# First loads cut to the half of the tokens and of the adaLN columns that the first matrix product reads

**Profiler page.** How to read it: one execution, slowest core, us unless ns; L and a number is a source line. 1 busy time by engine, 2 the same in 40 slices (tenths; PEclk the granted TensorE clock), 3 DMA queues, 4 the chain that set the end, 5 groups by cost and what they waited for, 6 DMA issues and landing times. The chain is left out here.

```text
span 2282.8 us, 32664 instructions
## 1 busy us (share of the span) xinstructions
PE 2205.8 (97%) x11267; PEld 1853.5 (81%) x11267; DVE 1550.5 (68%) x2218; ACT 849.4 (37%) x1540; POOL 1526.0 (67%) x1384
## 2 busy tenths in 40 slices
PE   5999999999999999999999999899999999999998
PEld 3788889888888888888777878787888888888887
DVE  3864666668796499977999978778886344443434
ACT  3331112223221589863343358824321322222223
POOL 2655555845995677767889854386887866666652
PEclk8999999999999999999999999999999999999999
DMA  9445445614457666634333375353533111111242
GB/s 358 126 130 177 122 137 175 199 42 152 138 189 216 200 165 164 161 140 161 89 129 116 130 194 160 98 215 93 202 103 92 58 47 54 56 56 56 65 175 92
DMA packets 187250, 310.14 MB, mean 136 GB/s; under 512 B 25741, under 2 KB 74569, under 8 KB 185937
## 3 DMA queue, kind: packets, MB, share of 16 engines
q1 hardware_dynamic: 149104, 217.24, 32.6%
q10 hardware_dynamic: 37984, 90.82, 10.9%
HBM read 249.24 MB, written 58.75 MB: 135 GB/s over the span
## 5 line engine op out<-in xcount | busy, mean ns | idle before, releaser
L1461 PE MATMUL PS<-HXH,WH 128*128 128x512 f32 x1664 | 656.2, 394 | 20.1 <-DVE HXL L2982 4.7
L1462 PE MATMUL PS<-HXL,WH 128*128 128x512 f32 x1664 | 649.5, 390 | 0.0
L1463 PE MATMUL PS<-HXH,WL 128*128 128x512 f32 x1664 | 649.1, 390 | 0.0
L1258 POOL TENSOR_TENSOR WL<-RAW,WH 128x512 fp32r<-128x512 f32 x400 | 566.5, 1416 | 33.4
L1255 POOL TENSOR_SCALAR WH<-RAW 128x512 fp32r<-128x512 f32 x400 | 320.6, 801 | 390.1 <-PE PS L1463 213.2
L1461 PEld LDWEIGHTS PS<-HXH,WH 128*128 128x128 f32 x1664 | 313.3, 188 | 93.7 <-DVE HXL L2982 4.7
L1463 PEld LDWEIGHTS PS<-HXH,WL 128*128 128x128 f32 x1664 | 313.2, 188 | 66.2
L1462 PEld LDWEIGHTS PS<-HXL,WH 128*128 128x128 f32 x1664 | 313.4, 188 | 65.2 <-issue 1.9
L3289 DVE TENSOR_TENSOR Y<-PS,Y 128x1024 f32<-128x1024 f32 x56 | 68.4, 1223 | 100.0 <-PE PS L1463 100.0
L1461 PE MATMUL PS<-AHH,WH 128*128 128x512 f32 x320 | 124.9, 390 | 0.8 <-ACT Y L2519 0.4
L1463 PE MATMUL PS<-AHH,WL 128*128 128x512 f32 x320 | 124.6, 389 | 0.0
(11 more groups left out here) (432 smaller groups left out, 4825.7 us busy)
## 6 DMA issues: line engine op xcount, KB each, us to landing
RAW<-in_ada_w SPq DMA_DIRECT2D x160, 256.0 KB, 2.8
RAW<-in_w_in_ab SPq DMA_DIRECT2D x88, 256.0 KB, 2.7
RAW<-in_w_in SPq DMA_DIRECT2D x56, 256.0 KB, 2.7
RAW<-in_w_ffn_in SPq DMA_DIRECT2D x112, 128.0 KB, 2.1
RAW<-in_w_ffn_out SPq DMA_DIRECT2D x54, 256.0 KB, 3.5
XR<-XX ACTq DMA_DIRECT2D x3, 4096.0 KB, 14.2
XX<-XR ACTq DMA_DIRECT2D x3, 4096.0 KB, 13.0
RAW<-in_w_in_c SPq DMA_DIRECT2D x40, 256.0 KB, 2.6
```

Source lines behind the costliest of these rows:

```text
L1258: g.tensor_tensor(WL[:, sw, 0:m], raw_of(n)[:, 0:m], WH[:, sw, 0:m].bitcast(F32), ALU.subtract).then_inc(gpsimd_done, 1)
L1461: mm(out, wh, xh, start=first, stop=False, **kw)
L1462: mm(out, wh, xl, start=False, stop=False, **kw)
L1463: return mm(out, wl, xh, start=False, stop=last, **kw)
```

**Old kernel.**

- Time, median of 3 (lowest to highest): 2291.17 us (2290.03 to 2291.45)
- The profiled execution: its own time: 2284.56 us
- its span in the profile: 2282.8 us
- mean granted TensorE clock: 0.992
- TensorE busy: 2205.8 us (97%)
- VectorE, GpSimd, ScalarE busy: 1550.5, 1526.0, 849.4 us
- HBM traffic: 249.24 MB read, 58.75 MB written

**Task.**

```python
shift, scale, gate = adaln(c[:, None, :], ada_w[layer], ada_b[layer])   # silu(c) @ w + b, split in 3
shift_c, scale_c, gate_c = adaln(c_ctx, ada_w[layer], ada_b[layer])
h = rms_norm(x, norm_g[layer]) * (1.0 + scale) + shift
...
z = h @ w_in                                                            # u, v, g_a, x_b, g_b
```

**Modification.**

`x` is loaded in halves: tokens 0 to 511 at once, the others behind the first four weight tiles. The adaLN weights are loaded in halves by columns: for shift and scale together, first the columns of slices 0 to 3 (4 MB in all), later those of slices 4 to 7. The squares of `h0` are summed by ScalarE over the rows of the untransposed half, and their root's reciprocal is spread by four transposes, in place of eight squares, seven additions and a matmul on the transposed half. The other half's transposes, the second half of shift and scale, and the context's transposes are put between the matmuls of the first product, at fixed places (`mids`: after slice and bank). Weight tiles 4 to 7 now wait for the second half's adaLN matmuls. The context's copy to HBM has a semaphore of its own.

```diff
+    ev("xload", "xload")
+    for i in range(4):
+        ev("tx", ("tx", i), i=i)
     ev("params", "params")
-    for k in range(KT):
-        ev("tx", ("tx", k), k=k)
-    ev("sum", ("sum", 0, "h0"), n=0, part="h0")
-    ev("ada", ("ada", 0), v=0)
-    ev("txc", "txc")
-    ev("stat", ("stat", 0, "h0"), n=0, part="h0")
-    ev("adac", ("adac", 0), v=0)
-    ev("ada", ("ada", 1), v=1)
-    ev("adac", ("adac", 1), v=1)
+    ev("rst0", "rst0")
+    ev("ada", ("ada", 0), half=0)
+    ev("adac", ("adac", 0), half=0)
+    ev("apply", ("apply", 0, "h0", 0), n=0, part="h0", ks=range(0, 4))
+    for i in range(2):
+        ev("tx1post", ("tx1", i), i=i)
     ev("spill", ("spill", 0), n=0)
-    ev("apply", ("apply", 0, "h0"), n=0, part="h0")
+    ev("adarow", ("ada", 1), half=1)
+    ev("adacpost", ("adac", 1), half=1)
+    ev("apply", ("apply", 0, "h0", 1), n=0, part="h0", ks=range(4, KT))
+    ev("txcpost", "txc")
...
-    lin(("xb", "h0"), "ab", "xb", "h0", w, last=True, turn=True)
+    lin(("xb", "h0"), "ab", "xb", "h0", w, last=True, turn=True,
+        mids={(0, 3): [("tx1", 0)], (1, 1): [("tx1", 1)], (2, 1): [("ada", 1)], (2, 3): [("adac", 1)], (4, 3): ["txc"]})
...
-        XRAW = at("XRAW", [10, D], F32, HREG)
+        XRAW, CRAW = at("XRAW", [8, D], F32, HREG), at("CRAW", [2, D], F32, HREG + 73728)
...
-        EARLY = [at("EARLY0", [16, HALF], F32, WREG), at("EARLY1", [16, HALF], F32, HREG + 40960)]
+        EARLY = [[[at(f"EARLY{v}{i}{q}", [4, HALF], F32, o_) for q, o_ in enumerate(at_)] for i, at_ in enumerate(of_v)]
+                 for v, of_v in enumerate((((WREG, WREG + 16384), (WREG + 8192, WREG + 24576)),
+                                           ((HREG + 49152, HREG + 57344), (HREG + 40960, HREG + 65536))))]
...
-            for v in range(2):
-                if v:
-                    sp.dma_start(XRAW[:, 8:10, :], a["ctx"].rearrange("b (t p) d -> p (b t) d", p=P)).then_inc(ctx_loaded, 16)
-                    did(ctx_loaded, "ctx", by=16)
-                for i in range(16):
-                    m, k, n2 = a["ada_w"][0], i // 2, i % 2
-                    sp.dma_start(EARLY[v][:, i, :], m[k * P:(k + 1) * P, v * D + n2 * HALF:v * D + (n2 + 1) * HALF]
-                                 ).then_inc(early_loaded[v][i // 4], 16)
-                    did(early_loaded[v][i // 4], ("early", v, i // 4), by=16)
+            def load_early(i):
+
+                for v in range(2):
+                    for k in range(KT):
+                        sp.dma_start(EARLY[v][i][k // 4][:, k % 4, :],
+                                     a["ada_w"][0][k * P:(k + 1) * P, v * D + i * HALF:v * D + (i + 1) * HALF]
+                                     ).then_inc(early_loaded[v][i][k // 4], 16)
+                        did(early_loaded[v][i][k // 4], ("early", v, i, k // 4), by=16)
+
+            def load_rest():
+
+                sp.dma_start(XRAW[:, 4:8, :],
+                             a["x"].rearrange("b (t p) d -> p (b t) d", p=P)[:, 4:8, :]).then_inc(x1_loaded, 16)
+                did(x1_loaded, "xraw1", by=16)
+                load_early(1)
+                sp.dma_start(CRAW[:, :, :], a["ctx"].rearrange("b (t p) d -> p (b t) d", p=P)).then_inc(ctx_loaded, 16)
+                did(ctx_loaded, "ctx", by=16)
+
+            load_early(0)
...
+                    load_rest()
...
-                    pool.wait_ge(products_done, upto("job", ("ada", 0)))
+                    pool.wait_ge(products_done, upto("job", ("ada", WPOS[n] // 4)))
...
+            def early_rows(name):
+
+                i = name[1]
+                pe.wait_ge(scalar_done, upto("cond"))
+                for q in range(2):
+                    for v in range(2):
+                        pe.wait_ge(*of("early", v, i, q))
+                        for r in range(4):
+                            ins = mm(bank(name, v, p0=32 * r, p1=32 * r + 32), COND[:, 4 * q + r, :], EARLY[v][i][q][:, r, :],
+                                     start=q == 0, stop=q == 1, skip_group_check=True)
+                ins.then_inc(products_done, 1)
+                did(products_done, ("job", name))
+
...
+            def first_mid(name):
+
+                for job_before in prev[name]:
+                    pe.wait_ge(*of("free", job_before))
+                if name[0] == "ada":
+                    early_rows(name)
+                elif name[0] == "adac":
+                    early_columns(name)
+                elif name[0] == "tx1":
+                    pe.wait_ge(x1_loaded, upto("xraw1"))
+                    for k in range(4):
+                        c0 = (4 * name[1] + k) * P
+                        for tb in range(4):
+                            ins = nc.tensor.transpose(bank(name, k)[:, tb * P:(tb + 1) * P], XRAW[:, 4 + tb, c0:c0 + P], IDF[:, :])
+                    ins.then_inc(products_done, 1)
+                    did(products_done, ("job", name))
...
-                    for tb in range(8):
-                        ins = nc.tensor.transpose(bank(name, tb // 4)[:, (tb % 4) * P:(tb % 4 + 1) * P],
-                                                  XRAW[:, tb, e["k"] * P:(e["k"] + 1) * P], IDF[:, :])
...
+                elif kind == "rst0":
+                    pe.wait_ge(vector_done, upto("rrs0"))
+                    for tb in range(4):
+                        ins = nc.tensor.transpose(bank(name, 0)[:, tb * P:(tb + 1) * P],
+                                                  SM[:, 12 + tb:13 + tb].broadcast_to([P, P]), IDF[:, :])
...
+                                for m in e.get("mids", {}).get((at_, j), ()) if j < 3 else ():
+                                    first_mid(m)
...
+                if kind == "xload":
+                    act.dma_start(XRAW[:, 0:4, :],
+                                  a["x"].rearrange("b (t p) d -> p (b t) d", p=P)[:, 0:4, :]).then_inc(x_loaded, 16)
+                    did(x_loaded, "xraw0", by=16)
+                    act.wait_ge(x_loaded, upto("xraw0"))
+                    for tb in range(4):
+                        if tb:
+                            act.wait_ge(scalar_done, so_far(scalar_done))
+                        A(SQUARES[:, :, :], XRAW[:, tb, :].rearrange("p (b n) -> p b n", n=HALF), ACT.Square,
+                          accum_out=SM[:, tb:tb + 1]).then_inc(scalar_done, 1)
+                        did(scalar_done, "sq0")
+                    act.wait_ge(scalar_done, upto("sq0"))
+                    act.wait_ge(gpsimd_done, upto("eps"))
+                    A(SM[:, 8:12], SM[:, 0:4], ACT.Sqrt, scale=1.0 / D, bias=EPT[:, :]).then_inc(scalar_done, 1)
+                    did(scalar_done, "rsd0")
+                elif kind == "rst0":
+                    act.wait_ge(products_done, upto("job", name))
+                    A(RST0["h0"][:, :], bank(name, 0), ACT.Copy).then_inc(scalar_done, 1)
+                    did(scalar_done, "rst0", ("free", name))
+                elif kind == "tx1post":
+                    act.wait_ge(products_done, upto("job", name))
+                    A(XX[:, 4 * e["i"]:4 * e["i"] + 4, HALF:T], PS[:, 4 * setof[name]:4 * setof[name] + 4, :],
+                      ACT.Copy).then_inc(scalar_done, 1)
+                    did(scalar_done, ("free", name), *[("X", 0, 4 * e["i"] + k) for k in range(4)])
...
+                    i = e["i"]
+                    dve.wait_ge(products_done, upto("job", name))
+                    v.tensor_scalar(XX[:, 2 * i:2 * i + 2, 0:HALF],
+                                    PS[:, 4 * setof[name]:4 * setof[name] + 2, :], 1.0, None, ALU.mult).then_inc(vector_done, 1)
+                    did(vector_done, ("xfirst", i), ("free", name))
+                elif kind == "rst0":
+                    dve.wait_ge(scalar_done, upto("rsd0"))
+                    v.reciprocal(SM[:, 12:16], SM[:, 8:12]).then_inc(vector_done, 1)
+                    did(vector_done, "rrs0")
...
-                    lag = 1 if name == ("apply", 0, "h0") else 2
-                    dve.wait_ge(vector_done, upto("mod", {0: 1, 1: 4, 2: 7, 4: 10}[n]))
-                    dve.wait_ge(vector_done, upto("coef", n))
+                    lag = 1 if (n, part) == (0, "h0") else 2
+                    if (n, part) == (0, "h0"):
+                        dve.wait_ge(scalar_done, upto("rst0"))
+                        dve.wait_ge(vector_done, upto("coef", 0, name[3]))
+                    else:
+                        dve.wait_ge(vector_done, upto("mod", {0: 1, 1: 4, 2: 7, 4: 10}[n]))
+                        dve.wait_ge(vector_done, upto("coef", n))
```

More of the change, by code:

```diff
@@ L483, in program @@
         AHH, AHL = at("AHH", [2, T], F32R, HREG + 65536), at("AHL", [2, T], F32R, HREG + 73728)
-        XRAW = at("XRAW", [10, D], F32, HREG)
+        XRAW, CRAW = at("XRAW", [8, D], F32, HREG), at("CRAW", [2, D], F32, HREG + 73728)
         WH, WL = at("WH", [WSLOTS, HALF], F32R, WREG), at("WL", [WSLOTS, HALF], F32R, WREG + 16384)
         RAW = at("RAW", [RSLOTS, HALF], F32, WREG + 32768)
```

(138 more changed lines are left out.)

**Predicted.** It took a start-up chain of loads, transposes, adaLN vectors and normalising as the limit, then TensorE; 32 + 24 + 10 + 3, plus 1 or 2, ends the first product at 70 us against 77.0, giving 2284.5 us (2279.5 to 2290.5).

**Outcome.** About level: a run takes 0.26% more time than it did.

The changed kernel is slower: 2294.46 us median of 13 runs (2289.07 to 2296.12) against 2287.83 us for the kernel before, measured again beside it (13 runs, 2283.05 to 2291.45). The ratio is 1.0026, 95% interval 1.0019 to 1.0034. Forecast was a gain of about 7 us; measured is a loss of 6.6 us. The forecast stood on 2291.17 us for the kernel before, a median of 3 runs; over 13 runs that kernel took 3.3 us less.

What follows compares the result with a forecast made beforehand.

Steps and rivals of the forecast that it cites:

- The first product starts near 32 us, 20 us earlier: Kernel start: 6 MB instead of 12 must land first, about 19 us; adaLN matmuls end near 24, about 8 us more follow.
- The second half lands near 38 us and holds nothing up: Loads during the first product: the second half lands behind 14 MB, near 38 us; its inserted work takes about 10 us.
- A stall of 2 to 3 us ahead of slice 4: Inside the first product: slice 4 needs adaLN columns ready only 8 us behind their matmuls, a stall of 2 to 3 us.
- The clock costs as much as before or more: First product: clock was 0.54 in its first 5 us, as much or more expected; 1 or 2 us with buffer waits.
- The first product ends at 70 us, 7 us earlier: First product's end: 32 + 24 + 10 + 3, and 1 or 2 for clock and buffer waits, gives 70 us against 77.0.
- What the first product's end gains reaches the kernel's end, because TensorE is busy nearly always behind it: Behind the first product: TensorE is busy 97% of the span, so its gain of about 7 us should reach the end.
- The strongest way to the other side: First product: lower clock throughout, 10 us more, and late h1 squares delaying its normalising; about 2295 us; slower by over 0.2%: 0.07.

**Why the prediction was wrong.**

It forecast 2284.5 us (2279.5 to 2290.5) and gave slower by over 0.2% a chance of 0.07; the time was 2294.46 us. The forecast took the kernel before at 2291.17 us, where 13 later runs give 2287.83 us. So the effect was missed by more than the time was: a gain of 7 us was forecast, a loss of 6.6 us measured.

The main cause: ScalarE works through its queue in order, and 16 squares (of the other token half and of the context) stand ahead of the copy that empties the banks of the first product. With the loads halved the product ends 5.1 us earlier (71.9 against 77.0 us), but these squares start 4.9 us later (66.5 against 61.6 us) and still last 15 us, so the copy begins at 81.04 instead of 77.10 us. TensorE waits 10.61 us instead of 1.58 us, starts the second product 3.9 us later than before, and runs its first 12 matmuls at the lower clock, 2.6 us more: 6.5 us, against 6.6 us measured between the medians. Moving just the context's eight squares behind that copy brought the changed kernel to 2285.82 us, 8.6 us less; the same move in the kernel before gave 2287.33 us against 2288.09 us, nothing that can be told.

Step by step:

- *The first product starts near 32 us, 20 us earlier.* Right: 31.78 us. The second half of the first adaLN weights landed later than estimated (TensorE still waited for transfers until 22.65 us, not 19), which cost little, as the transposes and small parameters filled that time; the adaLN matmuls ended at 23.7 us, forecast 24.
- *The second half lands near 38 us and holds nothing up.* The time of landing was not what counted: its matmuls ran at 45.66 us with no wait before them.
- *A stall of 2 to 3 us ahead of slice 4.* Right: 1.98 us, and the next 8 matmuls at the lower clock, 1.6 us more.
- *The clock costs as much as before or more.* Right: the granted clock was 0.54 from 27.5 to 38 us, the level that the kernel before had in its product's first 5 us.
- *The first product ends at 70 us, 7 us earlier.* Mis-sized by 2 us in the profiled execution: 71.9 us. With the lower clock falling elsewhere the same product ended at 69.0 and 68.6 us in two other kernels that differ only in the place of ScalarE's squares, so this size varies by 3 us with the clock.
- *What the first product's end gains reaches the kernel's end, because TensorE is busy nearly always behind it.* This step failed, and it decided the result. Being busy behind a point says nothing about what would hold the next job if the point came earlier. The trace of the kernel before showed it: its copy waited 0.47 us for the product, behind squares that had ended 0.4 us before. The next product could start at most 0.4 us sooner, however early the first one ended, unless the squares became earlier too; and the change made them later.
- *The strongest way to the other side: the lower clock through the whole product, and late squares delaying the other half's normalising, about 2295 us.* The time fits, the mechanism doesn't, and the fit is partly luck: from 2291.17 us this way was a loss of 4 us, not of 6.6. The lower clock did not last through the product (1.00 from 38 to 53 us), and the squares hurt through the copy behind them on their own engine, not through the sum that they feed: in the changed kernel TensorE took that sum at 93.73 us without a wait, and with both runs of squares put behind the copy, so that the sum comes later still, it waited 1.22 us for it and the kernel took 2286.71 us.

Even with the copy out of the way the forecast gain of 7 us did not come. With the context's squares moved behind the copy, and with both runs of squares moved, the profiled kernels were 3.6 and 3.7 us ahead of the kernel before at 382 us. Their medians are 2285.82 us and 2286.71 us against 2288.09 us, with intervals that reach 1.0000. So the traces speak for a gain of some 3.6 us and the medians for one of 1.4 to 2.3 us that may be nothing; its size stays open. How it divides between the halved loads and the squares taken by rows was not tried.

**What to carry to other kernels.**

Before counting a gain at the end of one job, look at what the next job waits for. Then look at the engine that gives it: how long had that instruction itself been idle, and for what? A copy that waited 0.47 us for the matmuls has 0.47 us of slack, and everything ahead of it in the same queue is then the limit. When work is moved later into a busy stretch, follow the engine that reads it first: a copy that waits for moved transposes holds up all that stands behind it there. The copy that frees the banks for the next product belongs ahead of work that is needed only later. How far this goes is read from who needs that work: with the other token half's squares moved behind the copy as well, TensorE waited 1.22 us for their sum, and the time did not fall any further (2286.71 against 2285.82 us).

**What the hardware showed.**

Behind waits of TensorE more time was lost than their length. After the wait of 10.61 us the clock was at its lower level for 5.3 us of dense matmuls; after a wait of 2.76 us, with the context's squares moved, 0.57 was granted over the 4 us that followed; and even behind 1.92 us, with both runs moved, the first three matmuls ran at full speed and the next eight or so at half. After the 1.58 us of the kernel before there was no fall. The same stall inside the first product went both ways: 1.98 us in the changed kernel was followed by eight matmuls at the lower level, 1.61 us in the kernel with the context's squares moved by none. "TensorE: Matmul & The Clock Gate" of the Trainium skill, What's actually happening, has an idle TensorE fall back to 1.2 GHz from 2.4; the trace agrees, with 0.50 granted in the wait from 77 to 83 us.
